# Head-norm logarithms grouped, a pool copy moved among the exponentials, and the first eight expert choices numbered by themselves

**Trace summary.** One profiled execution on the slowest core, in us unless ns is written; L12 is line 12 of the kernel. 1 busy time (PEld: TensorE's weight loads), 2 busy tenths in 40 slices (PEclk: granted clock), 3 DMA queues, 4 the chain that ended last, 5 costly groups with the idle time before them and its releaser, 6 DMA issues.

```text
span 3241.9 us, 34946 instructions
## 1 busy us (share of the span) xinstructions
PE 3016.5 (93%) x13098; PEld 2009.3 (62%) x13098; DVE 1940.5 (60%) x4473; ACT 644.6 (20%) x1581; POOL 615.3 (19%) x558
## 2 busy tenths in 40 slices
PE   8999999999999999999999888888989988888887
PEld 8958997995976898786685333333448643333322
DVE  7744432776764523210275877777757487777775
ACT  1113121111102223010153111111125321111110
POOL 0010000101001000100012434443421144444442
PEclk9999999999999999999999999999999999999999
DMA  6443223444543323464336999999983599999998
GB/s 232 174 157 128 104 92 129 178 174 156 195 171 141 130 79 115 145 248 154 112 116 237 422 421 418 417 412 414 420 357 119 202 421 421 421 412 416 416 417 351
DMA packets 114937, 830.38 MB, mean 256 GB/s; under 512 B 12880, under 2 KB 13136, under 8 KB 14160
## 3 DMA queue, kind: packets, MB, share of 16 engines
q0 software_dynamic: 73728, 536.90, 40.0%
q1 hardware_dynamic: 39456, 281.29, 24.1%
q10 hardware_dynamic: 1584, 9.95, 0.8%
HBM read 827.05 MB, written 1.05 MB: 255 GB/s over the span
## 4 chain that ended last, share of the span: by engine, by line
PE 65%; DMA 23%; DVE 6%; issue 4%; ACT 1%; POOL 0%; POOLq 0%; DVEq 0%; SPq 0%; ACTq 0%
DMA arena<-table_uv,idx 22%; PE bank L348 11%; PE bank L2444 9%; PE bank L443 9%; PE bank L503 6%; PE bank L701 5%; PE bank L375 4%; PE bank L430 4%; PE bank L937 3%; PE bank L2131 2%; PE bank L2316 2%; DVE arena L3025 1%; PE bank L599 1%; DVE diag L3033 1%; PE bank L2390 1%
## 5 line engine op out<-in xcount | busy, mean ns | idle before, releaser
L2444 PE MATMUL bank<-arena,diag 128*128 128x512 f32 x2048 | 1019.3, 624 | 187.7 <-DVE diag L3033 181.1
L2444 PEld LDWEIGHTS bank<-arena,diag 128*128 128x128 f32 x2048 | 361.5, 193 | 721.2 <-DVE diag L3033 453.3
L3025 DVE CUSTOM_DVE_ANT_0 arena<-arena 128x1024 f32<-128x1024 f32 x512 | 625.6, 1222 | 262.2 <-DMA arena<-table_uv,idx 258.9
L3109 POOL DMA_INDIRECT arena<-table_uv,idx x512 | 542.8, 1060 | 931.3 <-PE bank L2444 717.0
L2681 ACT ACTIVATE dots<-dots 128x1 f32<-128x1 f32 x512 | 103.8, 203 | 1089.9 <-DVE dots L3025 1089.6
L1811 POOL TENSOR_TENSOR x_tok<-arena,ktail 128x1024 f32<-128x1024 f32 (+1 forms) x12 | 27.0, 2251 | 1531.2 <-ACT arena L967 1531.2
L348 PE MATMUL bank<-x,ring 128*128 128x256 f32 x1440 | 316.0, 382 | 0.0
L348 PEld LDWEIGHTS bank<-x,ring 128*128 128x128 f32 x1440 | 275.5, 192 | 39.6 <-issue 1.9
L3033 DVE TENSOR_SCALAR diag<-cst,dots,soft 128x128 f32<-128x128 f32 x512 | 175.9, 344 | 0.0
L701 PE MATMUL bank<-x,ring 128*128 128x256 f32 x768 | 173.1, 379 | 0.0
L701 PEld LDWEIGHTS bank<-x,ring 128*128 128x128 f32 x768 | 143.2, 190 | 18.8 <-issue 1.0
(11 more groups left out here) (556 smaller groups left out, 4064.4 us busy)
## 6 DMA issues: line engine op xcount, KB each, us to landing
ring<-stream SPq DMA_DIRECT2D x258, 1024.0 KB, 4.8
arena<-table_uv,idx POOLq DMA_INDIRECT x512, 13.0
ktail<-ln_rows ACTq DMA_DIRECT2D x6, 1024.0 KB, 5.0
arena<-mem_rows SPq DMA_DIRECT2D x2, 1024.0 KB, 9.7
arena<-stream SPq DMA_DIRECT2D x2, 1024.0 KB, 6.9
sq<-keys ACTq DMA_DIRECT2D x2, 1024.0 KB, 4.7
cst<-consts SPq DMA_DIRECT2D x1, 1547.0 KB, 8.1
cst<-consts SPq DMA_DIRECT2D x1, 1089.0 KB, 14.4
```

Of the source, the lines that this page charges most:

```text
L2444: last = mm(bank[4 + 2 * tt + half][:, :], diag[:, n % DIAGS, :], row_slot(n)[:, D + 512 * half:D + 512 * half + 512], start=(h == 0 and k ...
L3025: v.tensor_tensor_reduce(u, u, tok[:, tt, :], 1.0, 0.0, ALU.mult, ALU.add, dots[:, tt, k:k + 1]).then_inc(u_used.sem, 1)
L3109: g.indirect_dma_start(out=row_slot(n), out_offset=None, in_=peer_uv, in_offset=bass.IndirectOffsetOnAxis(ap=idx[:, h % 2, tt, k:k + 1], a ...
```

**Old kernel.**

| what | value |
|---|---|
| median of three runs | 3241.88 us (3241.27 to 3243.1) |
| profiled execution, and its span | 3243.7 us, 3241.9 us |
| PE, DVE, ACT, POOL busy in the span | 93%, 60%, 20%, 19% |
| chain that ended last | PE 65%, DMA 23%, DVE 6%, issue 4% |
| expert gathers | 512, of 1060 ns on GpSimd's side; first issued at 1749.87 us |
| first choice, first layer of the block, VectorE | key scores read at 1739.81, index of the best eight sums sought from 1744.59, places from 1745.98, numbers done at 1748.83 us |
| a 128x512 and a 128x256 TENSOR_TENSOR on VectorE there | 0.69 us, 0.42 us |
| DMA busy share in 2 us stretches from 1746 us | 0.90, 0.83, 0.69, 0.79, 1.03, 0.98, 1.01 |

**Task.**

```python
for l in range(DEPTH):                                   # DEPTH = 2
    xn = rmsnorm(x, norm_mix[l])
    u_pool, u_conv, u_diff, u_sc, u_mem = jnp.split(xn @ w_in[l], IN_SPLITS_2, axis=-1)
    ...                                                  # five mixers; in diff and mem attention:
    q, k = rmsnorm(q, qk_g[0]), rmsnorm(k, qk_g[1])      # per head
    ...                                                  # in diff attention:
    p = jax.nn.softmax(sc, axis=-1); a = p[:, 0] - lam * p[:, 1]
    ...
    x = x + cat @ w_out[l]
    x = x + peer_ffn(rmsnorm(x, norm_ffn[l]), ...)

def peer_ffn(xn, wq, subkeys, u_tab, v_tab):             # 8 heads, 128 keys, top 16
    top_s, top_i = lax.top_k(sc, PEER_TOPK)              # per half of the query
    cand = top_s[..., 0, :, None] + top_s[..., 1, None, :]
    best, ci = lax.top_k(cand, PEER_TOPK)                # 16 of 256 sums
    idx = i1 * PEER_N_KEYS + i2                          # numbers of the experts
    ...                                                  # rows u_tab[idx], v_tab[idx], gelu, weighted sum
```

**Patch.** In each of the second block's layers, three things are done in another order, or in other pieces. Three head norms take their logarithms one after another and then their exponentials. The copy of the pool projection stands behind the fourth of the 16 exponentials of the softmax instead of ahead of all, and three taps of the convolution move from ahead of the softmax difference to behind it. The first choice of 16 experts gets its numbers in two halves of eight; the first eight gathers wait for the first half alone.

```diff
-                def head_root(n, i, b):
-                    act.wait_ge(qk_ms.sem, qk_ms.at(l, n + 1))
-                    inverse_root(sq[:, 2 * i:2 * i + 2, :].rearrange("p c t -> p (c t)"), bank[b][:, :], qk_std)
+                def head_roots(*heads):
+                    for n, i, b in heads:
+                        act.wait_ge(qk_ms.sem, qk_ms.at(l, n + 1))
+                        step.did(fn(sq[:, 2 * i:2 * i + 2, :].rearrange("p c t -> p (c t)"), bank[b][:, :], ACT.Ln, bias=eps[:, 0:1]))
+                    step.join()
+                    for n, i, b in heads:
+                        root = sq[:, 2 * i:2 * i + 2, :].rearrange("p c t -> p (c t)")
+                        fn(root, root, ACT.Exp, scale=-0.5).then_inc(qk_std.sem, 1)
...
-                head_root(0, 1, 3)
-                head_root(1, 2, 4)
-                head_root(2, 0, 5)
+                head_roots((0, 1, 3), (1, 2, 4), (2, 0, 5))
                 read(fn(sg[:, :], projected(S_GATE)[:, :], ACT.Sigmoid), S_GATE)
                 heads_with_squares(S_UM, 3, 2)
-                head_root(3, 3, 7)
-                read(fn(pp[:, :, POOL_EDGE:POOL_EDGE + T], projected(S_POOL)[:, :].rearrange("p (a t) -> p a t", a=GT),
-                        ACT.Copy), S_POOL)
+                head_roots((3, 3, 7))
...
                 for n in range(16):
                     fn(ds[:, n, :], ds[:, n, :], ACT.Exp, bias=sm[:, 1, n:n + 1],
                        accum_out=sm[:, 2, n:n + 1]).then_inc(ds_exp.sem, 1)
+                    if n == POOL_COPY_AT:                # 3
+                        read(fn(pp[:, :, POOL_EDGE:POOL_EDGE + T], projected(S_POOL)[:, :].rearrange("p (a t) -> p a t", a=GT),
+                                ACT.Copy), S_POOL)
...
-                conv_part(8, 14)
+                conv_part(8, 11)
...                                                      # wait for 16 exponentials, then the difference
-                conv_part(14, 21)
+                conv_part(11, 21)
...
+                def places_of_half(part):
+
+                    some = slice(part * TOPK // 2, (part + 1) * TOPK // 2)
...                                                      # as places, picked and numbers, on eight choices
+                    stt(idx[:, 0, 0, some], pick[:, 0, some], float(KEYS), pick[:, 1, some], ALU.mult, ALU.add).then_inc(idx_ready.sem, 1)
+
+                def first_choice():
+
+                    keys_first8(0, 0)
+                    keys_masked(0, 0)
+                    keys_next8(0, 0)
...                                                      # the 256 sums
+                    step.did(v.max(best[:, 0, 0:8], sums))
+                    step.join()
+                    step.did(v.max_index(besti[:, 0:8], best[:, 0, 0:8], sums))
+                    places_of_half(0)
+                    step.did(v.match_replace(masked[:, :], best[:, 0, 0:8], sums, -3e38))
+                    step.join()
+                    step.did(v.max(best[:, 0, 8:16], masked[:, :]))
+                    v.tensor_scalar(gsum[:, 0, 0, 0:1], best[:, 0, 0:1], -1.0, None, ALU.mult)
+                    step.join()
+                    v.max_index(besti[:, 8:16], best[:, 0, 8:16], masked[:, :]).then_inc(best_ready.sem, 1)
+                    dve.wait_ge(best_ready.sem, best_ready.at(l, 1))
+                    places_of_half(1)
...
-                for k in TOPK_PARTS:
-                    topk_part(0, 0, k)
+                first_choice()
                 mixed(1, 0)
                 mixed(1, 1)
                 over_root(l, 1, 1)
...
                     if k == 0:
-                        passed(idx_ready, idx_ready.at(l, h * TT + tt + 1))
+                        passed(idx_ready, idx_ready.at(l, 1 if n == 0 else h * TT + tt + 2))
+                    if n == TOPK // 2:
+                        passed(idx_ready, idx_ready.at(l, 2))
```

More of the change, by code:

```diff
@@ L1835 @@
 G_POOL, G_CONV, G_DIFF, G_SHORT, G_MEM = range(5)
+POOL_COPY_AT = 3
 OUT_ORDER = (G_POOL, G_DIFF, G_MEM, G_SHORT, G_CONV)
@@ L2045, in second_block @@
         gate_exp = sig("gate_exp", TT * PEER_HEADS)
-        idx_ready = sig("idx_ready", TT * PEER_HEADS)
+        idx_ready = sig("idx_ready", TT * PEER_HEADS + 1)
         row_loaded = [sig(f"row_loaded{k}", 16 * GATHERS // SLOTS) for k in range(SLOTS)]
@@ L2987, in numbers @@
                     stt(idx[:, h % 2, tt, :], pick[:, 0, :], float(KEYS), pick[:, 1, :], ALU.mult, ALU.add).then_inc(idx_ready.sem, 1)
+                def places_of_half(part):
+                    some = slice(part * TOPK // 2, (part + 1) * TOPK // 2)
+                    step.join()
+                    step.did(v.tensor_scalar(digit[:, 0, some], besti[:, some], 4, None, ALU.logical_shift_right))
+                    step.did(v.tensor_scalar(digit[:, 1, some], besti[:, some], TOPK - 1, None, ALU.bitwise_and))
+                    step.join()
+                    iota = cst[:, IOTA16:IOTA16 + TOPK].unsqueeze(1).unsqueeze(1).broadcast_to([P, 2, TOPK // 2, TOPK])
+                    step.did(v.tensor_tensor(hot[:, :, some, :], digit[:, :, some].unsqueeze(3).broadcast_to([P, 2, TOPK // 2, TOPK]),
+                                             iota, ALU.is_equal))
+                    step.join()
+                    step.did(v.tensor_tensor(hot[:, :, some, :], hot[:, :, some, :],
+                                             topi[:, :, :].unsqueeze(2).broadcast_to([P, 2, TOPK // 2, TOPK]), ALU.mult))
+                    step.join()
+                    step.did(v.tensor_reduce(pick[:, :, some], hot[:, :, some, :], AX.X, ALU.add))
+                    step.join()
+                    step.did(v.tensor_scalar(pick[:, 1, some], pick[:, 1, some], float(l * EXPERTS), None, ALU.add))
+                    step.join()
+                    stt(idx[:, 0, 0, some], pick[:, 0, some], float(KEYS), pick[:, 1, some], ALU.mult, ALU.add).then_inc(idx_ready.sem, 1)
@@ new lines, in first_choice @@
+                def first_choice():
+                    keys_first8(0, 0)
+                    keys_masked(0, 0)
+                    keys_next8(0, 0)
+                    step.join()
+                    step.did(v.tensor_tensor(cand[:, :, :], top[:, 0, :].unsqueeze(2).broadcast_to([P, TOPK, TOPK]),
+                                             top[:, 1, :].unsqueeze(1).broadcast_to([P, TOPK, TOPK]), ALU.add))
+                    step.join()
+                    step.did(v.max(best[:, 0, 0:8], sums))
+                    step.join()
+                    step.did(v.max_index(besti[:, 0:8], best[:, 0, 0:8], sums))
+                    places_of_half(0)
+                    step.did(v.match_replace(masked[:, :], best[:, 0, 0:8], sums, -3e38))
+                    step.join()
+                    step.did(v.max(best[:, 0, 8:16], masked[:, :]))
+                    v.tensor_scalar(gsum[:, 0, 0, 0:1], best[:, 0, 0:1], -1.0, None, ALU.mult)
+                    step.join()
+                    v.max_index(besti[:, 8:16], best[:, 0, 8:16], masked[:, :]).then_inc(best_ready.sem, 1)
+                    dve.wait_ge(best_ready.sem, best_ready.at(l, 1))
+                    places_of_half(1)
```

**Estimate beforehand.** TensorE was taken to pace the mixing stage and DMA the row gathers behind it. Two layers of 4.3 + 1.2 us gave 11 us less: 3231 us, range 3226 to 3238.

**Outcome.** About level: a run takes 0.25% less time than it did.

The changed kernel takes 3235.45 us (median of 20 runs, 3233.05 to 3238.72) where the kernel before takes 3242.98 us (20 runs, 3240.91 to 3247.08): ratio 0.9975, 95% interval 0.9968 to 0.9982, so 7.5 us less. 11 us less had been forecast.

The account below looks back on a forecast made before the run.

Parts of the forecast that it names:

- Head norms: Mixing stage: one table load for three Ln/Exp pairs lets TensorE's scores start 2.0 us earlier, right behind its projection.
- Pool copy and taps: TensorE's softmax-difference wait: four exponentials fill the copy's 4.28 us wait, convolution steps ahead fall from 12 to 6; 2.3 us per layer.
- feared stretch of the difference: VectorE's 5.6 us difference, stretched by GpSimd's pooling beside it, eats the 4.3 us; time 3244 us, strongest way to no gain.
- The sum of 4.3 us per layer: TensorE's two waits in the mixing stage: of 4.8 us some 4.3 come out in each layer.
- First choice: Row gathers: half pass starts first gather 2.2 us earlier, second half ends 1.2 us later; gain 1.2 us per layer.
- DMA's idle room: Around the first gathers: DMA had about 1.6 us of idle room, of which 1.2 us per layer was taken as gain.
- the delay of the second token tile: Behind the first choice: later additions to x hold the second token tile back a little, so 1.2 us per layer is taken.

**Why the prediction was right in its direction, and too large.**

**The main cause.** The change gains by what it does to TensorE's waits in the mixing stage. From the head norms' squares to the first key scores TensorE takes 121.4 us before and 116.5 us after, in each of two layers: its wait of 2.07 us for the head norms is gone, that of 2.71 us for the softmax difference is 0.75 us, and the work behind them runs at the full clock. With the grouped logarithms, the moved copy and the moved taps alone, and the first choice as before, the kernel took 3234.6 us against 3242.94 us; with the first choice alone it took 3245.45 us.

**Head norms, forecast 2.0 us per layer: right.** The forecast said that one table load in place of a load at every step lets the scores start right behind TensorE's projection. They do: the wait of 2.07 us is gone in both layers. The Trainium skill's page "ScalarE: Activation LUTs", section "Table sets: the hidden batching unit", advises grouping by table set, and by it logarithm and exponential can share one set and one load. This trace has a load of 1.28 us at each change between the two, so here the measurement decides, and the grouping is what saved the loads.

**Pool copy and taps, forecast 2.3 us per layer: near, and the copy alone brings nothing.** The wait ahead of the transposes of the softmax difference fell from 2.71 to 0.75 us, by 1.96 us. With the logarithms grouped and the copy moved but the taps left, the twelve convolution steps took 10.25 us and the wait was 2.71 us again; the time was 3240.02 us against 3243.92 us before, about what the grouped logarithms bring alone (3240.0 against 3242.94 us). The taps without the copy were not run. An estimate from the run with the logarithms alone: there the sixteen exponentials end at 1656.86 us, the difference's chain starts at 1658.47 behind the twelve steps, and the transposes follow at 1664.78 after a wait of 2.69 us. A chain that started with the end of the exponentials would leave a wait of about 1.1 us, so most of the 1.96 us would be the taps'. The feared stretch of the difference beside GpSimd's pooling is real: its eight steps took 4.62 us in place of 3.26 us. That is 1.4 us, not the 4.3 us that would have eaten the gain. The page "GPSIMD Engine Reference" of the Trainium skill, section "1. Specifications", has the two engines share their SBUF interfaces, with contention when a VectorE instruction reads two SBUF inputs. The trace agrees for the taps, 0.85 us a step beside the pooling and 0.40 us without it.

**The sum of 4.3 us per layer: its size was near by luck, its parts were not.** It came out at 4.97 us. The two waits gave 2.07 + 1.96 = 4.03 us. A new wait of 0.75 us for the end of the convolution took some of it, and 3.28 us remain; it comes from the six steps moved behind the difference, since it is absent with the taps put back. The other 1.7 us the forecast did not have: behind its waits TensorE had run part of its work at the lower clock. In the first layer of the kernel before, the span from transposes to the difference's outputs is 7.80 us (1675.60 - 1667.80), and 6.12 us after (1669.13 - 1663.01). In the second layer the same loss lay at the scores, which take 5.38 us before and 3.62 us after. TensorE's rows of the kernel before, and a window of those scores (TensorE's busy time, granted clock as a share of full, DMA share, GB/s):

```profile
1675.60 3.73 PE L2282 MATMUL bank<-arena,dvz 128*128 128x128 f32 x32
...
2453.01 5.38 PE L2227 MATMUL bank<-arena,qall 128*128 128x256 f32 x16 [2.08 <-ACT sq L2532]
```

```profile
2453.00:2456.00 3.00, 2.99 (x10) 0.70 0.69 289
```

The granted clock there is 0.70 of full (0.68 in a window of the first layer's transposes); after, it is 1.00 in every window read at these places. The Trainium skill's page "TensorE: Matmul & The Clock Gate", section "What's actually happening", knows two levels, 1.2 and 2.4 GHz, and has the lower one after idling. The trace agrees on the two levels: 16 transposes take 3.62 us at a granted clock of 0.54 (with the logarithms alone) and 1.97 us at 1.00 (after). Whether the clock falls behind a wait of this length differs between executions, as the last section shows; in the eight layers profiled with both mixing parts it never fell there, and in six of the eight others it did.

**First choice, forecast a gain of 1.2 us per layer: the step that failed.** The forecast priced the early start by DMA's idle room and called the delay of the second token tile "a little". The early start came as forecast, 2.2 us. But eight slots hold the gathers, and the ninth waits until TensorE has used the first row. In VectorE's order that comes behind the second tile's key scores, and these come behind both halves of the numbers. GpSimd's ninth gather before, and its timeline after, from the first gather to the ninth:

```profile
1767.82 1.51 POOL L3109 DMA_INDIRECT arena<-table_uv,idx  x1 [5.75 <-PE bank L2444]
```

```profile
1742.18 1.11 POOL L3157 DMA_INDIRECT arena<-table_uv,idx  x1 [81.89 <-issue]
...
1750.13 0.93 POOL L3157 DMA_INDIRECT arena<-table_uv,idx  x1 [0.30 <-issue]
1759.18 0.94 POOL L3157 DMA_INDIRECT arena<-table_uv,idx  x1 [8.12 <-PE bank L2391]
1764.79 0.94 POOL L3157 DMA_INDIRECT arena<-table_uv,idx  x1 [4.67 <-PE bank L2445]
```

Seven gathers are out by about 1751 us; the eighth waits 8.12 us for the second tile's queries, the ninth 4.67 us for a slot. The ninth now comes 31.11 and 31.02 us behind the key scores in the two layers, where it came 28.66 and 29.06 us behind them, so 2.0 to 2.5 us later. Of this delay 1.4 us is the later start of the additions to x (10.97 us after the key scores against 9.58), and part of the rest is TensorE's clock: in the first layer it waits 4.34 us for the second tile in place of 2.95, and then takes 6.45 us for that tile's 32 query matmuls where it took 5.19 (granted clock 0.56 against 0.71; 6.32 against 6.09 us in the second layer). The stretches around the ninth gather after (length in us; busy time of TensorE, its weight loads, VectorE, ScalarE and GpSimd, with counts; granted clock; DMA share; GB/s):

```profile
1762.00:1766.00 4.00, 3.98 (x12) 2.11 (x13) 3.96 (x17) 0.20 (x1) 0.94 (x1) 1.00 0.84 346
1766.00:1770.00 4.00, 3.69 (x14) 2.02 (x14) 3.93 (x13) 0.40 (x2) 1.25 (x2) 1.00 0.91 307
```

In the kernel before both shares are 1.01. Much of the room that the early gathers filled was given back as a hole: 4 x (0.16 + 0.09) = 1.0 us. Three runs bear on it. With all eight gathers held until both halves were numbered, the hole was gone and the time was 6.9 us under its kernel before against 7.5 us. So the early start is worth 0.6 us by this and 1.6 us by plain medians (3237.01 - 3235.45): little, though not shown to be nothing. With the second half's numbers moved behind the second tile's additions, norm and copy, the early start kept, DMA's share stayed at 0.99 to 1.00 in the first layer (0.91 at the lowest in the second, where the full change has 0.85) and the time was 3232.81 us. With the choice alone the share fell to 0.56 and the median was 2.5 us over the kernel before. In place of 2.4 us gained, the first choice costs 0.85 us by medians (3235.45 - 3234.6), which is 3.25 of the 3.5 us that the whole gain fell short. That difference, and the 2.5 us, each lie within the spread of the runs. What the runs exclude is the forecast gain: the interval with the choice alone (0.9997 to 1.0015) leaves at most 1 us. That the choice costs time rests on the ninth gather, which is late in every kernel that numbers both halves ahead of the additions.

**What stays open.** Mixing gives 9.9 us by the traces, and with mixing alone the median moved by 8.3 us. The gather stages of both layers together take 1381.3 to 1383.0 us in the four kernels that have the program of before there, one profiled execution of each, and no run settles why. Differences of 1 to 2 us in the first choice are about that size.

**What to carry to other kernels.**

An earlier start of a transfer pays little if what frees its buffers comes later for it: look for the wait of the first transfer that needs a used slot (here the ninth gather), not of the first one. Work put ahead of a serial chain is charged to the chain, so look whether the second part of a split can go behind it. A wait of TensorE can cost more than its length, so read the granted clock behind it.

**What the runs showed that was not expected.**

- A wait of 2.7 us is not enough to say whether TensorE's clock falls behind it. Behind 2.69 us with the logarithms alone the granted clock was 0.54, behind 2.71 us with the copy moved and the taps left 1.00. The work behind took 7.79 us and 6.12 us to the same point. In the kernel before, 2.71 us were followed by 0.68 in the first layer and by 1.00 in the second.
- Beside the pooling it is not always VectorE that pays. The 128x2048 multiplication of the difference took 2.29 us with the pooling beside it, as without. GpSimd's four products of that time took 5.26 us in place of 3.40 us.
- Three exponentials behind one table load took 1.67 us together where one took 0.63 us, so the second and third cost 0.52 us each.
